# Layer 0's unit-norm rows: eight partition-broadcast transfers from DRAM in place of 48 small matmuls

## The edit

The spreads leave TensorE, and with them the rounded halves of `units` and the rounded identity. After tile 11's reciprocal, SyncE stores the 8 rows into a DRAM tensor; eight transfers read one row each and write it into all 128 partitions of a buffer in SBUF that is free by then. Six of them are issued after the load of weights 14, two after the load of weights 16. VectorE multiplies two tiles after each of the products 15, 16, 17 and 18. Products alternate between the PSUM sets without spreads between them.

```diff
-    units = [gate_tile[:, CH * n:CH * (n + 1)] for n in range(3)]
+    unit_rows = nc.dram_tensor("unit_rows", [8, TP], F32).ap()
+    units = gate_tile[:, 0:CH]
+    spread_in = (Z[:, 2, :], Z[:, 3, :], Z[:, 0, :], Z[:, 1, :], zg[:], gate_tile[:], Z[:, 2, :], Z[:, 3, :])
+    spread_from = {17: 2, 18: 3, 19: 6, 20: 7, 21: 4, 22: 5}
+    spread_at = {15: (0, 1), 16: (2, 3), 17: (4, 5), 18: (6, 7)}
...
-        view = {u: sets[n % 2] for n, u in enumerate(order)}
+        view = {("product", g): sets[g % 2] for g in range(total)}
...
+            def unit_spread(j):
+                sp.dma_start(spread_in[j], bass.AP(tensor=unit_rows.tensor, offset=TP * j, ap=[[0, P], [1, TP]])).then_inc(s[f"unit{j}"], 16)
             for g in range(3, total):
                 weights(g)
+                if g == 13:
+                    sp.wait_ge(dve_.sem, dve_.at("unit"))
+                    for c in range(3):
+                        sp.dma_start(unit_rows[:, CH * c:CH * (c + 1)], units[32 * c:32 * c + 8, :]).then_inc(s["unit_rows"], 16)
+                if g == 14:
+                    sp.wait_ge(s["unit_rows"], 48)
+                    sp.wait_ge(pe_.sem, pe_.at(("sums", 7)))
+                    sp.wait_ge(act_.sem, act_.at(("silu", 11)))
+                    for j in range(6):
+                        unit_spread(j)
+                if g == 16:
+                    sp.wait_ge(dve_.sem, dve_.at(("spread", 1)))
+                    unit_spread(6)
+                    unit_spread(7)
...
-            def spread(j):
-                acc = claim(("spread", j))
-                for x in (1, 2):
-                    for c in range(3):
-                        p = slice(32 * c, 32 * c + 8)
-                        mm = pe.matmul(acc[:, c, :], r32(identr[p, 32 * c + j:32 * c + j + 1]).broadcast_to([8, P]), r32(units[x][p, :]), start=(x == 1), stop=(x == 2))
-                mm.then_inc(pe_.sem, pe_.mark(("spread", j)))
...
-                if g == 13:
-                    need(dve_, "unit_low")
-                if g in mlstm_of:
-                    spread(g - 13)
...
-                if g == 11:
-                    need(dve_, "unit")
-                    step("unit_high", A.activation(r32(units[1]), units[0], ACT.Copy))
...
-                if g == 12:
-                    need(act_, "unit_high")
-                    step("unit_low", V.tensor_tensor(r32(units[2]), units[0], r32(units[1]), ALU.subtract))
-                    need(pe_, ("product", 13))
-                    scale_rows(13)
...
-                if g in mlstm_of:
-                    j = g - 13
-                    what = ("spread", j)
-                    need(pe_, what)
-                    step(("free", what), V.tensor_tensor(v3(Z[:, 8 + j, :]), v3(Z[:, 8 + j, :]), view[what], ALU.mult))
+                for j in spread_at.get(g, ()):
+                    dve.wait_ge(s[f"unit{j}"], 16)
+                    step(("spread", j), V.tensor_tensor(Z[:, 8 + j, :], Z[:, 8 + j, :], spread_in[j], ALU.mult))
```

More of the change, by code:

```diff
@@ L386, in filled, with load_x @@
     return slice(0, min(CH, TOK - CH * c))
-def load_x(pr, I, xT, hn, plain, xin, junk, state, hist, wcol, identr, gcols, rstd, C, ps, following):
+def load_x(pr, I, xT, hn, plain, xin, junk, state, hist, wcol, gcols, rstd, C, ps, following):
     nc = pr.nc
@@ L515, in _ @@
                         lower(i - 1)
-                    if i == 4:
-                        step("identr", V.tensor_copy(r32(identr), ident[:]))
                 lower(NC)
@@ L1671, in layer0_products @@
     sumsel, eps = room([P, 8, 8]), room([P, 1])
-    identr = W["identr"]
+    unit_rows = nc.dram_tensor("unit_rows", [8, TP], F32).ap()
     quarter = [slice(32 * q, 32 * q + 4) for q in range(4)]
@@ L1695, in column @@
         return (1024 if gate_of[g] < 4 else 3080 - 512) + P * gate_of[g]
-    order = []
-    for g in range(total):
-        order.append(("product", g))
-        if g in mlstm_of:
-            order.append(("spread", g - 13))
     raw, half, one = W["raw"], W["half"], W["ones"][:].unsqueeze(1).to_broadcast([P, KT, P])
     with pr.stage("products", steps=["pe", "act", "dve", "pool"],
-                  sems=["w0", "w1", "high", "split", "small", "keep", "saved", "beta", "st", "G0", "G1"]) as (block, s):
+                  sems=["w0", "w1", "high", "split", "small", "keep", "saved", "beta", "st", "G0", "G1", "unit_rows"] + [f"unit{j}" for j in range(8)]) as (block, s):
         pe_, act_, dve_, pool_ = s["pe"], s["act"], s["dve"], s["pool"]
         sets = [ps[:, 1536 * k:1536 * (k + 1)].rearrange("p (c n) -> p c n", n=512)[:, :, 0:CH] for k in (0, 1)]
-        view = {u: sets[n % 2] for n, u in enumerate(order)}
+        view = {("product", g): sets[g % 2] for g in range(total)}
         row8, row_end, unit_sums, turned = ps[:, 3072:4096], bank(ps, 2)[:, CH:CH + TP - NPROMPT], bank(ps, 6)[:, 0:CH], bank(ps, 7)
@@ L1786, in claim @@
                     need(dve_, ("free", claimed[n - 2]))
-                assert order[n] == what
                 claimed.append(what)
@@ L1891, in _ @@
                     need(dve_, "unit_mean")
-                    step("unit_root", A.activation(units[0], units[0], ACT.Sqrt))
+                    step("unit_root", A.activation(units, units, ACT.Sqrt))
                 if g == 1:
@@ L2008, in scale_rows @@
                     need(act_, ("silu", 10 + g - 17))
+                if g in spread_from:
+                    need(dve_, ("spread", spread_from[g]))
                 if mlstm_of.get(g) in (2, 3):
@@ L2030, in _ @@
                         dve.wait_ge(s[f"G{n % 2}"], 16 * (n // 2))
+                    else:
+                        need(dve_, ("spread", spread_from[g]))
                     step(("free", what), V.tensor_tensor(v3(gt[n % 2]), acc, v3(row[:]), ALU.mult))
@@ L2036, in _ @@
                         dve.wait_ge(s["beta"], 16)
-                    if g != 13:
-                        scale_rows(g)
+                    scale_rows(g)
                 if 9 <= g <= 11:
@@ L2047, in _ @@
                     need(pe_, ("sums", 7))
-                    step("unit_mean", V.tensor_scalar(units[0], unit_sums, eps[:, 0:1], None, ALU.add))
-                if g == 12:
-                    need(act_, "unit_high")
-                    step("unit_low", V.tensor_tensor(r32(units[2]), units[0], r32(units[1]), ALU.subtract))
-                    need(pe_, ("product", 13))
-                    scale_rows(13)
+                    step("unit_mean", V.tensor_scalar(units, unit_sums, eps[:, 0:1], None, ALU.add))
                 if g in conv_of:
@@ L2057, in _ @@
                     need(act_, "unit_root")
-                    step("unit", V.reciprocal(units[0], units[0]))
+                    step("unit", V.reciprocal(units, units))
                 if g == 2:
@@ L2776, in layer0 @@
             W = {"raw": c2.enter_context(nc.sbuf_tensor("raw0", [P, 2, KT, P], F32)), "half": half, "ones": Cc["ones"], "ident": Cc["ident"]}
-            small, gate_tile, identr = (c2.enter_context(nc.sbuf_tensor("small0", [P, 1500], F32)), two_ways(nc, c2, "gate_tile", [P, TP]),
-                                        two_ways(nc, c2, "identr", [P, P]))
-            W["identr"] = identr
+            small, gate_tile = c2.enter_context(nc.sbuf_tensor("small0", [P, 1500], F32)), c2.enter_context(nc.sbuf_tensor("gate_tile", [P, TP], F32))
             small = Arena(small[:])
             hist, wcol = small([P, 12, 24]), small([P, 12, 4])
-            load_x(pr, I, xT, hn, Z[:, 12:20, :], zflat[:, 5 * TP:5 * TP + 4 * DM].rearrange("p (a d) -> p a d", a=4), Z[:, 4, 0:DM], zflat, hist, wcol, identr[:],
+            load_x(pr, I, xT, hn, Z[:, 12:20, :], zflat[:, 5 * TP:5 * TP + 4 * DM].rearrange("p (a d) -> p a d", a=4), Z[:, 4, 0:DM], zflat, hist, wcol,
                    gcols, rstd, Cc, ps, (W, [dict(w=w[:, 1544:1544 + P])]))
```

## What the kernel has to compute

```python
mq, mk, mv, mo, mi, mf, gq, gk, gv, gz, gb, ga = _split((h @ w_in).astype(f32), EVEN_SPLITS)
conv_out, conv1 = causal_conv(jnp.concatenate([gq, gk, gv], axis=-1), conv0, conv_w)
cq, ck, cv = _split(conv_out, (GD_KW, GD_KW, GD_VW))
cq = l2norm(cq.reshape(B, T, GD_HEADS, GD_DK)) * GD_DK ** -0.5
ck = l2norm(ck.reshape(B, T, GD_HEADS, GD_DK))
```

## Where the time went without the edit

| | |
|---|---|
| time, median of 3 runs | 3339.22 us (3337.01 to 3341.02) |
| span of the profiled execution | 3337.4 us |
| TensorE matmul (PE) busy | 3175.2 us, 95% |
| TensorE weight load (PEld) busy | 2973.2 us, 89% |
| VectorE (DVE) busy | 1792.8 us, 54% |
| GpSimd (POOL) busy | 1623.6 us, 49% |
| ScalarE (ACT) busy | 1098.8 us, 33% |
| the 48 spread matmuls (L1827) | first at 216.3 us, last at 312.0 us |

### One profiled run, no edit

One profiled execution on the slowest core, in us unless ns is written; L12 is line 12 of the kernel. 1 busy time (PEld: TensorE's weight loads), 2 busy tenths in 40 slices (PEclk: granted clock), 3 DMA queues, 4 the chain that ended last, 5 costly groups with the idle time before them and its releaser, 6 DMA issues. The chain is left out here.

```text
span 3337.4 us, 55379 instructions
## 1 busy us (share of the span) xinstructions
PE 3175.2 (95%) x22290; PEld 2973.2 (89%) x22290; DVE 1792.8 (54%) x2711; ACT 1098.8 (33%) x1984; POOL 1623.6 (49%) x1048
## 2 busy tenths in 40 slices
PE   8999998899999999999999999899899999999997
PEld 8999978799999999998888688788759999999997
DVE  5971155734755587763002254565555755576775
ACT  5320145323333443341000234233232433343334
POOL 4443222544777787774321121111104477787775
PEclk9999998899999999999999999899999999999998
DMA  4111231321344464423232332000142244464431
GB/s 148 42 40 45 77 73 47 72 102 54 123 145 145 170 210 141 140 86 134 78 109 63 77 70 49 22 6 8 35 133 98 69 159 141 144 229 142 141 123 67
DMA packets 335650, 330.00 MB, mean 99 GB/s; under 512 B 72133, under 2 KB 256959, under 8 KB 334980
## 3 DMA queue, kind: packets, MB, share of 16 engines
q1 hardware_dynamic: 329868, 326.01, 31.2%
q10 hardware_dynamic: 5528, 0.45, 0.1%
HBM read 221.81 MB, written 95.79 MB: 95 GB/s over the span
## 5 line engine op out<-in xcount | busy, mean ns | idle before, releaser
L2333 PE MATMUL ps<-u_r,wslots_r 128*128 128x272 f32 x5400 | 702.6, 289 | 5.7 <-ACT hn L2464 2.2
L2333 PEld LDWEIGHTS ps<-u_r,wslots_r 128*128 128x128 f32 x5400 | 688.8, 189 | 7.3 <-issue 4.5
L2333 PE MATMUL ps<-hn_r,wslots_r 128*128 128x272 f32 x2856 | 516.6, 290 | 4.8 <-ACT u L2464 4.5
L2333 PE MATMUL ps<-low_r,wslots_r 128*128 128x272 f32 x2544 | 474.1, 288 | 3.4 <-DVE xT L2668 1.6
L2333 PEld LDWEIGHTS ps<-hn_r,wslots_r 128*128 128x128 f32 x2856 | 420.4, 190 | 5.5 <-issue 4.7
L2668 DVE TENSOR_TENSOR xT<-xT,ps 128x544 f32<-128x544 f32 x448 | 314.4, 715 | 181.7 <-PE ps L2333 181.5
L2333 PEld LDWEIGHTS ps<-low_r,wslots_r 128*128 128x128 f32 x2544 | 379.2, 189 | 4.3 <-POOL wslots_r L2557 1.8
L1797 PE MATMUL ps<-hn_r,wslots_r 128*128 128x364 f32 (+1 forms) x1392 | 274.1, 330 | 6.2 <-DVE Z L2012 4.9
L2557 POOL TENSOR_TENSOR wslots_r<-rawm,wslots_r 128x512 fp32r<-128x512 f32 x150 | 226.4, 1514 | 72.4 <-ACT wslots_r L2446 72.4
L1797 PEld LDWEIGHTS ps<-hn_r,wslots_r 128*128 128x128 f32 x1392 | 235.7, 189 | 12.7 <-DVE Z L2012 7.6
L2557 POOL TENSOR_TENSOR wslots_r<-rawn,wslots_r 128x512 fp32r<-128x512 f32 x128 | 199.7, 1565 | 94.0 <-ACT wslots_r L2446 93.9
(11 more groups left out here) (734 smaller groups left out, 6309.9 us busy)
## 6 DMA issues: line engine op xcount, KB each, us to landing
hidden_rows<-u SPq DMA_DIRECT2D x112, 272.0 KB, 2.0
u<-hidden_rows SPq DMA_DIRECT2D x56, 544.0 KB, 4.3
low<-hidden_rows SPq DMA_DIRECT2D x32, 544.0 KB, 4.6
hidden_rows<-hn SPq DMA_DIRECT2D x64, 272.0 KB
rawm<-in_w_down SPq DMA_DIRECT2D x64, 256.0 KB, 3.6
raw<-in_w_in_even SPq DMA_DIRECT2D x28, 512.0 KB
rawm<-in_w_up SPq DMA_DIRECT2D x56, 256.0 KB, 3.5
hidden_rows<-low SPq DMA_DIRECT2D x48, 272.0 KB, 2.1
```

Source lines behind the costliest of these rows:

```text
L2333: m = pe.matmul(acc(i)[:, c], r32(w), r32(moved[:, qw * c:qw * (c + 1)]), start=start, stop=stop, skip_group_check=True)
```

## Forecast, written ahead of the run

The prediction took TensorE, with 29 products following each other, to bound the kernel here; -12.2 + 8 + 5 gave about +1 us, slower transfers and a lower clock added some, so likeliest 3342 us, range 3329 to 3354.

## Measured

Over 14 runs of each, the changed kernel takes 3345.61 us in the median (3338.35 to 3355.99) and the kernel before 3339.9 us (3331.74 to 3343.48).

The account below looks back on a forecast made before the run.

Parts of the forecast that it names:

- What the change removes: On TensorE's path, eight spreads go, each 1.53 us with its idle time: 12.2 us less.
- The stall ahead of product 15: Weights 15 wait behind the last SiLU and six transfers; product 15 starts near 237, a stall of some 8 us.
- The stall ahead of product 17: Second multiplication's wait, two transfers, weights 17 and split: 17 us against one product of 12, a stall of 5 us.
- The wait for the reciprocal: In SyncE's queue, weights 14 come after the reciprocal (ends at 209.8); little harm, GpSimd's split still just fits before product 14.
- the granted clock after a stall: On TensorE, a lower clock after a stall would add some time, as would slower transfers of one repeated row.
- a change within 0.2%: Outcome for the whole kernel's time: neither faster nor slower by over 0.2%, chance 0.43.
- The way to the other side: Transfers flow fast enough, or beside the weights, so both stalls nearly vanish and 12 us stay gained: 3328 us.

## Looking back

### Why the prediction was right, and which term was too small

The main cause of the measured outcome: weight loads stand in SyncE's queue behind the new waits and transfers, so that TensorE, which bounds this stage, stops ahead of three products. With every part of the change in place and only the weights issued ahead of those waits and transfers, the kernel took 3327.11 us, 13.4 us less than the kernel before (ratio 0.996, 0.9946 to 0.9973), where the change as made takes 7.3 us more (1.0022).

- What the change removes. The prediction counted eight spreads at 1.53 us, 12.2 us in all, as time of TensorE, including the idle time behind each spread. Right in size: with the weights issued ahead, the stage, from the scaling of product 11 to that of product 28, took 198.23 us against 210.14 before, 11.9 us less. Its reason for the idle part, that product and spread share one PSUM set, is not the kernel's: the spread takes the other set, so that each product comes back into the set of the product before it and waits for VectorE's scaling of that one (the 0.86 us end with the scaling).
- The stall ahead of product 15. The prediction had six transfers and the weights behind them on the path, put the product's start near 237 us and the stall at 8 us. Right: the start was at 237.31, the wait 8.21 us. That the start fits so closely is in part luck: the transfers were issued at 218.88 and not near 217, and they and the weights took 13.5 us and not 15. With transfers of a fourteenth of the volume and all waits kept, 2.21 us of the wait were left, so 6.0 us are the volume, and the rest is the late issue. The Trainium skill, page "DMA: Bandwidth & Descriptors", section "Queues, rings and completion order", says that each DMA engine takes the descriptors of one issuing engine's ring in order. The trace agrees: weights 15 came 10.3 us after their issue behind full transfers and 4.7 us behind narrow ones.
- The stall ahead of product 17, expected at 5 us from a chain of 17 us against one product of 12. Right: 5.39 us. With the weights of products 14 and 15 alone issued ahead it stayed at 5.38 us, and the kernel took 3335.19 us. About 0.9 us of it the prediction did not have: VectorE's multiplications, which it put off the path, lengthened half a split that product 17 waits for from 2.35 to 3.27 us.
- The wait for the reciprocal was taken to do "little harm". Nearly right: weights 14 arrived at 210.91 us, and TensorE waited 1.40 us ahead of product 14.
- The term that was too small: the granted clock after a stall. The prediction said that it "would add some" and let about 2 us in for it and for slow transfers together. After both long waits the products began at half clock (0.50), three matmuls in 1.25 us and not in 0.66 to 0.74. Against the kernel with the weights ahead, the distances of the scalings grew by 10.55 us for the wait of 8.21 and by 7.31 for that of 5.39: the clock took 2.3 and 1.9 us. With extra matmuls in the waits the products began at full clock, and were 2.1 and 1.7 us shorter. Of slow transfers the trace shows nothing: from 222 to 232 us, with mostly the repeated rows under way, the DMA engines moved 351 GB/s, where the prediction had reckoned with about 300. The Trainium skill, page "TensorE: Matmul & The Clock Gate", section "What's actually happening", says that the clock has just two settings, half rate unless activity holds it at full. The trace agrees: 0.50 after the waits and 1.00 where extra matmuls filled them.

The sum by the runs: 11.9 us gained; 1.40 + 8.21 + 5.39 = 15.0 us of waits and 4.5 us of slow starts lost (19.5 in all: 1.63 up to the scaling of product 14, 10.55 to that of 15, 7.31 from 16 to 17); 7.6 us more in the stage, and 7.3 measured. The prediction had 13 us of stalls and some 2 us for the clock and slow transfers in place of 19.5, and so gave 3342 us for a measured 3345.61, inside its range of 3329 to 3354. It gave most weight to a change within 0.2% (0.43); the measured 0.22%, with an interval of 0.13 to 0.31, lies on that border. The way to the other side that it named, transfers that flow beside the weights so that the stalls vanish, for 3328 us, did not happen; it is what the kernel with the weights ahead does, 3327.11 us.

Left open: whether the stages behind this one lose or gain some microseconds by the clock, as the profiled executions seem to show. The changed kernel's lost 10 us there, that with the weights ahead gained 3. The timed runs agree with the stage's own difference within their intervals, and no run was made for it.

### What to carry to other kernels

Before work is moved from a bounding engine to transfers, look at what else the issuing queue carries: a wait or a large transfer put there delays every load behind it, and a double-buffered load has only the lead that its place in the queue gives it. Issue the loads that the bounding engine needs next first, and then wait for a late producer; here three numbers in the issue order were worth some 20 us (19.5 in the stage), more than the change was meant to save. Price a stall of TensorE above its length where the clock falls with it: here waits of 2.2 to 8.2 us cost another 1.8 to 2.3 us each.

### What the runs showed of the hardware

- A short wait cost almost as much clock as a long one. In the kernel whose transfers carry a fourteenth of the volume, waits of 2.21 and 2.38 us lengthened the distances of the scalings by 3.99 and 4.17 us against the kernel with the weights ahead (16.36 against 12.37, 16.10 against 11.93), so 1.8 us each beyond the wait, where waits of 8.21 and 5.39 us cost 2.3 and 1.9. After the wait of 2.21 us the clock fell late: it was still 1.00 when TensorE went on, from 231.25 to 232.33 us, and 0.57 from 232.33 to 236.30, where after the long waits it was 0.50 from the first matmul. The wait of 1.40 us ahead of product 14 cost 0.2, and the matmuls after it ran at full rate (three in 0.74 us).
- One row read by all 128 partitions was no slower here than a large reload (4,368 KB in 14.5 us, about 300 GB/s): in the changed kernel the DMA engines moved 351 GB/s from 222 to 232 us, and 419 GB/s from 228 to 229 us with a busy share of 1.04. The six transfers and the weights behind them took from 218.88 to 232.41 us.
- Multiplications with both operands in SBUF took longer beside GpSimd's splits, and the splits beside them. In the changed kernel the first two (L2074) fell where GpSimd was idle, the next two beside a split, and took twice as long, in VectorE's timeline:

```profile
252.83 2.50 DVE L2074 TENSOR_TENSOR Z<-Z 128x1092 f32<-128x1092 f32 x2
...
264.75 5.15 DVE L2074 TENSOR_TENSOR Z<-Z 128x1092 f32<-128x1092 f32 x2
```

  Before, with one operand in PSUM, each took 1.27 to 1.28 us. The two halves of splits that GpSimd began beside the second pair took 3.27 and 3.42 us, the halves before and behind 2.35 and 2.39. VectorE has time to spare in this stretch, but TensorE does not: the half of 3.27 us is the last thing that product 17 waits for (it ends at 268.75, the product starts at 268.89), so about 0.9 us of that wait of 5.39 us are put down to it. The Trainium skill, page "SBUF — State Buffer", section "SBUF: two separate sides", says that a VectorE operation with two SBUF inputs and a GpSimd operation that reads SBUF exclude each other on a shared pair of ports for a whole instruction. The trace agrees, in the lengthened operations on both sides.
